# Bonus sums taken in pieces inside the recurrence calls, and part of V's mixing and residual moved there

**Profiler page.** One profiled execution on the slowest core, in us unless ns is written; L12 is line 12 of the kernel. 1 busy time (PEld: TensorE's weight loads), 2 busy tenths in 40 slices (PEclk: granted clock), 3 DMA queues, 4 the chain that ended last, 5 costly groups with the idle time before them and its releaser, 6 DMA issues.

```text
span 2750.6 us, 45512 instructions
## 1 busy us (share of the span) xinstructions
PE 2615.5 (95%) x18123; PEld 2096.2 (76%) x18123; DVE 1685.6 (61%) x1884; ACT 1394.5 (51%) x1689; POOL 80.7 (3%) x113
## 2 busy tenths in 40 slices
PE   7999888999999999889999999988999999998998
PEld 6887567888888886567878878657888887866886
DVE  5545746755555556647665555677776777455675
ACT  4434433635444445334545444574775764455673
POOL 0001000000000001001000000000000000011000
PEclk9999999999999999999999999999999999989999
DMA  5447743545445559443545444303544444523443
GB/s 212 183 176 247 273 135 117 200 182 183 183 169 191 197 188 330 141 153 140 192 182 193 184 169 176 144 1 132 191 175 177 183 183 165 201 92 105 153 183 123
DMA packets 77708, 474.80 MB, mean 173 GB/s; under 512 B 9358, under 2 KB 13564, under 8 KB 27248
## 3 DMA queue, kind: packets, MB, share of 16 engines
q1 hardware_dynamic: 64656, 437.42, 43.2%
q0 software_dynamic: 8288, 30.93, 3.3%
q10 hardware_dynamic: 4608, 4.20, 0.6%
HBM read 463.81 MB, written 2.13 MB: 169 GB/s over the span
## 4 chain that ended last, share of the span: by engine, by line
PE 82%; DVE 7%; DMA 4%; ACT 4%; issue 1%; DVEq 1%; ACTq 0%; POOL 0%; SPq 0%; POOLq 0%
PE ACC L480 72%; PE TP L556 3%; PE MM L480 3%; DMA raw<-wstream 3%; DVE w_lo L1637 2%; PE TP L480 2%; ACT w_hi L1119 1%; DMA ADW<-wada 1%; DVE ST L2147 1%; PE TP L931 1%; ACT XX L1275 1%; DMA PREV<-V 0%; DVE PR L2159 0%; PE TP L740 0%; DVE TM L1921 0%
## 5 line engine op out<-in xcount | busy, mean ns | idle before, releaser
L1637 DVE TENSOR_TENSOR w_lo<-raw,w_hi 128x2048 fp32r<-128x2048 f32 (+2 forms) x371 | 836.1, 2273 | 367.1 <-ACT w_hi L1119 352.3
L1119 ACT ACTIVATE w_hi<-raw 128x2048 fp32r<-128x2048 f32 (+2 forms) x371 | 698.9, 1903 | 382.4 <-DMA raw<-wstream 298.8
L480 PE MATMUL ACC<-w_hi,HA_hi 128*128 128x512 f32 (+1 forms) x2032 | 800.4, 394 | 12.5 <-DVE w_lo L1637 5.6
L480 PE MATMUL ACC<-w_hi,HA_lo 128*128 128x512 f32 (+1 forms) x2032 | 790.8, 389 | 0.0
L480 PE MATMUL ACC<-w_lo,HA_hi 128*128 128x512 f32 (+1 forms) x2032 | 790.5, 389 | 0.0
L480 PEld LDWEIGHTS ACC<-w_hi,HA_hi 128*128 128x128 f32 x2032 | 383.9, 189 | 93.3 <-issue 12.4
L480 PEld LDWEIGHTS ACC<-w_hi,HA_lo 128*128 128x128 f32 x2032 | 383.4, 189 | 80.0
L480 PEld LDWEIGHTS ACC<-w_lo,HA_hi 128*128 128x128 f32 x2032 | 384.0, 189 | 75.4
L480 PE MATMUL ACC<-w_hi,FT_hi 128*128 128x512 f32 x616 | 246.1, 399 | 0.0
L480 PE MATMUL ACC<-w_hi,FT_lo 128*128 128x512 f32 x616 | 244.2, 396 | 0.0
L480 PE MATMUL ACC<-w_lo,FT_hi 128*128 128x512 f32 x616 | 244.1, 396 | 0.0
(11 more groups left out here) (340 smaller groups left out, 2845.5 us busy)
## 6 DMA issues: line engine op xcount, KB each, us to landing
raw<-wstream SPq DMA_DIRECT2D x367, 1024.0 KB, 4.8
ADW<-wada SPq DMA_DIRECT2D x56, 512.0 KB, 3.8
ADW<-wada SPq DMA_DIRECT2D x20, 1024.0 KB, 14.4
BC<-vecs POOLq DMA_DIRECT2D x16, 512.0 KB, 6.0
BIAS<-toe ACTq DMA_DIRECT2D x32, 128.0 KB, 2.9
BC<-mod_scr POOLq DMA_DIRECT2D x6, 512.0 KB, 4.6
MU<-mus POOLq DMA_DIRECT2D x2, 1280.0 KB, 11.3
WA<-lora POOLq DMA_DIRECT2D x2, 1024.0 KB, 9.9
```

The lines of the kernel that those rows point to most:

```text
L480: return pe.matmul(*a, skip_group_check=True, **k)
L1119: act.activation(w_hi[:, s, 0:w], unit[:, 0:w], ACT.Copy).then_inc(sem["hi_ready"], 1)
L1637: dve.tensor_tensor(w_lo[:, s, 0:w], unit[:, 0:w], w_hi[:, s, 0:w].bitcast(F32), ALU.subtract).then_inc(sem["lo_ready"], 1)
```

**Timings so far.**

- median of three runs: 2757.33 us (2753.94 to 2760.58)
- the profiled execution: own time, span: 2752.77 us, 2750.6 us
- TensorE matmul busy: 2615.5 us, 95%
- TensorE weight load busy: 2096.2 us, 76%
- VectorE busy: 1685.6 us, 61%
- ScalarE busy: 1394.5 us, 51%
- GpSimd busy: 80.7 us, 3%
- mean granted TensorE clock: 0.981 of full
- chain that ended last: PE 82%, DVE 7%, DMA 4%, ACT 4%, issue 1%, DVEq 1%

**Computes.**

```python
def token_shift_mix(p, mu):
    prev = jnp.pad(p, ((0, 0), (1, 0), (0, 0)))[:, :-1]
    return p + mu * (prev - p)

def rwkv7_time_mix(p, v_first, w0, w2, a0, a2, k_k, k_a, r_k, gn_g, gn_b, v0, v2):
    # r, k, v are 1024 columns each of the mixed p
    ...
    if v_first is None:
        v_first = v
    else:
        v = v + (v_first - v) * jax.nn.sigmoid(v0 + v_res_down @ v2)
    kk = heads(k * k_k)
    kk = kk / jnp.maximum(jnp.sqrt(jnp.sum(kk * kk, axis=-1, keepdims=True)), 1e-12)
    k = k * (1 + (a - 1) * k_a)
    ...
    _, y = lax.scan(step, state0, (r, decay, k, v, kk, a))   # time major, per head
    ...                                                      # group norm of y
    bonus = jnp.sum(r * k * r_k, axis=-1, keepdims=True) * v
    y = y + bonus.reshape(bsz, t, B_WIDTH)
```

**Modification.** The product for the bonus is no longer taken in `prepare` over the unscaled R and K. It is taken in each call over its own 512 columns of one token tile, from the R and K already scaled (their two factors are inverse to each other), in three steps: times the row r_k, times K, and the sum over each head. The r_k row now lands in a free half of EX, sent for after the second `keys_ready`. V's second half is mixed in the levels of call (0,0), one step to a level. V's residual in layer 1 goes by head halves: for g = 0, tile 0 in `prepare` and tile 1 at the head of call (0,1); for g = 1, both tiles in the levels of call (0,1). TensorE waits for `v_ready` in call (1,0) also. The SyncE queue sends for the first two gate weights ahead of modulation unit 20 instead of 19, and after the third `v_ready` (in call (0,1) of layer 1; it was in (0,0)).

```diff
--- before.py
+++ after.py
@@ -133,7 +133,7 @@
 
 
 ADA_WHOLE = 10
-GATE_AHEAD = 19
+GATE_AHEAD = 20
 
 
 def ada_parts(n):
@@ -314,7 +314,7 @@
         INV = (ACC[1], TPP)
 
         names = ["land0", "land1", "ada_land0", "ada_land1", "ada_land2", "ada_land3",
-                 ... "v_ready", "hi_ready", "lo_ready",
+                 ... "v_ready", "rk_land", "hi_ready", "lo_ready",
                  "unit_done", "acc_ready", "acc_free0", "acc_free1", "tp_ready", "tp_free0", "tp_free1",
                  "tf_ready", "hi_feat", "feat_ready", "xn_ready", "ss_ready", "rs_ready", "sil_ready",
                  "hid_ready", "bc_free", "phase_done", "p_ready", "mix_done", "shift0", "shift1", "zero_ready",
@@ -431,7 +431,7 @@
                 for n in range(ADA_UNITS):
                     if l and n == GATE_AHEAD:
                         eng.wait_ge(sem["ada_used"], ADA_UNITS * l + n + 1 - ADA_SLOTS)
-                        eng.wait_ge(sem["v_ready"], 1)
+                        eng.wait_ge(sem["v_ready"], 3)
                         for u in range(PB_END[l], PB_END[l] + RAW):
                             eng.wait_ge(sem["lo_ready"], u + 1 - RAW)
                             eng.dma_start(raw[:, u % RAW, :], wstream[u]).then_inc(sem[f"land{u % RAW}"], 16)
@@ -796,7 +796,7 @@
                     last.then_inc(sem["u_ready"], 1)
 
                 pe.wait_ge(sem["lg_ready"], c.next("lg_ready"))
-                if l and (g, t) == (0, 1):
+                if (g, t) == (1, 0) or l and (g, t) == (0, 1):
                     pe.wait_ge(sem["v_ready"], c.next("v_ready"))
                 for n in range(8):
                     for ch, tok in enumerate(CHUNKS):
@@ -1808,27 +1808,36 @@
                 dve.drain()
                 tt(whole(AA), whole(AA), whole(KK), ALU.mult)
                 dve.drain()
-                rk = vector()
-                tt(BP[:, :, :], R[:, :, :], both(rk), ALU.mult)
-                dve.drain().then_inc(sem["bc_free"], 1)
-                tt(whole(BP), whole(BP), whole(K), ALU.mult)
-                shift_mix(l, 6)
                 if l:
                     dve.wait_ge(sem["vf_land"], c.next("vf_land", 16))
                     dve.wait_ge(sem["vsig_ready"], c.next("vsig_ready", 2))
-                    v_residual(0)
+                    v_residual(slice(0, 1), 0)
                 scaled_keys(0)
                 scaled_rest(0)
                 dve.drain().then_inc(sem["keys_ready"], 1)
 
-            def v_residual(t, steps=range(3)):
-
+            def v_residual(t, g, steps=range(3)):
+
+                v, first, rate = (cols(z, g)[:, t, :] for z in (V, VF, VSIG))
                 for step in steps:
                     if step < 2:
-                        tt(VF[:, t, :], VF[:, t, :], (V, VSIG)[step][:, t, :], (ALU.subtract, ALU.mult)[step])
+                        tt(first, first, (v, rate)[step], (ALU.subtract, ALU.mult)[step])
                     else:
-                        tt(V[:, t, :], V[:, t, :], VF[:, t, :], ALU.add)
+                        tt(v, v, first, ALU.add)
                     dve.drain()
+
+            def bonus(l, g, t, step):
+
+                of, part = slice(512 * g, 512 * g + 512), EX[:, 0, 0:512]
+                if step == 0:
+                    if (g, t) == (0, 0):
+                        dve.wait_ge(sem["rk_land"], c.next("rk_land", 16))
+                    tt(part, R[:, t, of], EX[:, 1, of], ALU.mult)
+                elif step == 1:
+                    tt(part, part, K[:, t, of], ALU.mult)
+                else:
+                    dve.tensor_reduce(BN[:, t, 8 * g:8 * g + 8], part.rearrange("p (h d) -> p h d", d=HD), AX.X, ALU.add)
+                dve.drain()
 
             def scaled_keys(t):
                 dve.wait_ge(sem["exp_ready"], c.next("exp_ready"))
@@ -1845,17 +1854,22 @@
                 if t == 0:
                     last.then_inc(sem["exp_used"], 1)
 
-            def shift_mix(l, n):
+            def shift_mix(l, n, steps=range(3)):
 
                 p_, w, mu = shifted(l, n)
-                prev, dif = PREV[:, n % 2, :, 0:w], PREV[:, 1, :, :] if n == 6 else DIF[:, :, 0:w]
-                dve.wait_ge(sem[f"shift{n % 2}"], c.next(f"shift{n % 2}", 48))
-                tt(dif, prev, p_, ALU.subtract)
-                dve.drain()
-                tt(dif, dif, MU[:, mu:mu + w].unsqueeze(1).broadcast_to([P, NT, w]), ALU.mult)
-                dve.drain()
-                tt(p_, p_, dif, ALU.add)
-                dve.drain().then_inc(sem["mix_done"], 1)
+                prev = PREV[:, n % 2, :, 0:w]
+                dif = EX[:, 0, :].rearrange("p (t n) -> p t n", t=NT) if n == 6 else DIF[:, :, 0:w]
+                for step in steps:
+                    if step == 0:
+                        dve.wait_ge(sem[f"shift{n % 2}"], c.next(f"shift{n % 2}", 48))
+                        tt(dif, prev, p_, ALU.subtract)
+                        dve.drain()
+                    elif step == 1:
+                        tt(dif, dif, MU[:, mu:mu + w].unsqueeze(1).broadcast_to([P, NT, w]), ALU.mult)
+                        dve.drain()
+                    else:
+                        tt(p_, p_, dif, ALU.add)
+                        dve.drain().then_inc(sem["mix_done"], 1)
 
             def unit_keys():
 
@@ -1894,7 +1908,9 @@
 
                 if (g, t) == (0, 0):
                     scaled_keys(1)
-                    dve.tensor_reduce(BN[:, :, :].rearrange("p t h -> p (t h)"), heads(BP), AX.X, ALU.add)
+                if l and (g, t) == (0, 1):
+                    v_residual(slice(1, 2), 0)
+                    dve.drain().then_inc(sem["v_ready"], 1)
                 if t == 0:
                     dve.drain()
                     dve.memset(S[:, :, :], 0.0)
@@ -1922,10 +1938,20 @@
                            mask(C_LEVEL + CHUNK * j, 4, CHUNK), ALU.mult).then_inc(sem["tm_ready"], 1)
                     if g and j in (2, 3):
                         split(1)
-                    if l and (g, t) == (0, 0) and j < 3:
-                        v_residual(1, (j,))
+                    if (g, t) == (0, 0) and j < 3:
+                        shift_mix(l, 6, (j,))
+                        if l == 0 and j == 2:
+                            dve.drain().then_inc(sem["v_ready"], 1)
+                    if l and (g, t) == (0, 1) and j < 3:
+                        v_residual(slice(0, 2), 1, (j,))
                         if j == 2:
                             dve.drain().then_inc(sem["v_ready"], 1)
+                    if g == 0 and j >= 3:
+                        bonus(l, g, t, j - 3)
+                    if g and j in (0, 1, 4):
+                        bonus(l, g, t, min(j, 2))
+                if g == 0:
+                    bonus(l, g, t, 2)
                 for ch, rows in enumerate(CHUNKS):
                     at = 16 * g + 2 * t + ch
                     gam = GAM[:, at:at + 13:4].unsqueeze(2).broadcast_to([P, 4, CHUNK])
@@ -2449,8 +2475,6 @@
                         pool.dma_start(WA[:, :, :], lora[l]).then_inc(sem["param_land"], 16)
                     if n in (3, 4):
                         vector(row(10 * l + (V_KK if n == 3 else V_KA)))
-                    if n == 6:
-                        vector(row(10 * l + V_RK))
                     pool.wait_ge(sem["p_ready"], c.next("p_ready"))
                     if n >= 2:
                         pool.wait_ge(sem["mix_done"], 7 * l + n - 1)
@@ -2470,6 +2494,8 @@
                 if l:
                     pool.wait_ge(sem["lo_ready"], PB_END[l])
                     pool.dma_start(VF[:, :, :], vfirst_scr).then_inc(sem["vf_land"], 16)
+                pool.wait_ge(sem["keys_ready"], c.next("keys_ready", 2))
+                pool.dma_start(EX[:, 1, :], row(10 * l + V_RK)).then_inc(sem["rk_land"], 16)
                 pool.wait_ge(sem["mix_done"], c.next("mix_done", 7))
                 if not l:
                     pool.dma_start(vfirst_scr, V[:, :, :]).then_inc(sem["v_stored"], 16)
```

More of the change, by code:

```diff
@@ L316, in build @@
         names = ["land0", "land1", "ada_land0", "ada_land1", "ada_land2", "ada_land3",
-                 "ada_land4", "ada_land5", "ada_land6", "ada_land7", "ada_used", "ada_copied", "ada_sum", "gt_ready", "gt_copied", "bc0", "bc1", "kk_ready", "keys_ready", "kk_summed", "v_ready", "hi_ready", "lo_ready",
+                 "ada_land4", "ada_land5", "ada_land6", "ada_land7", "ada_used", "ada_copied", "ada_sum", "gt_ready", "gt_copied", "bc0", "bc1", "kk_ready", "keys_ready", "kk_summed", "v_ready", "rk_land", "hi_ready", "lo_ready",
                  "unit_done", "acc_ready", "acc_free0", "acc_free1", "tp_ready", "tp_free0", "tp_free1",
```

**Outcome.** The kernel needs nearly the same time, 0.3% less.

The kernel after takes 2748.26 us (median of 20 executions, 2740.23 to 2757.46). The kernel before, timed beside it, takes 2755.94 us (20 executions, 2746.81 to 2766.20). The medians differ by 7.7 us. The ratio is 0.997 with a 95% interval of 0.996 to 0.9979, so the kernel is faster by 0.2 to 0.4%, just above the 0.2% from which a change counts. Single executions of either kernel spread over 17 to 19 us, and one pair of traces can therefore not show a gain of this size by its spans.

What follows compares the result with a forecast made beforehand. In layer 1 VectorE was last before the change and TensorE's own queue after it; 4.4 to 5.6 us gained less 0.9 lost, a net of about 4.3 us, gave 2753.0 us, range 2747 to 2758.5 us.

Steps and rivals of the forecast that it cites:

- Who is last in layer 1: Ahead of layer 1's calls: VectorE is last before; afterwards TensorE's queue, its last sums starting at 1112.3 instead of 1116.72 us.
- That not all of what leaves VectorE would count: Ahead of layer 1's first key: some 10 us leave VectorE, but only 4.4 to 5.6 us are gained.
- That layer 0 brings nothing: Layer 0's sums start at 318.90 us with no idle; TensorE's queue is already last, so the removal brings nothing.
- The cost of the steps inside the calls: Steps moved into the calls are nearly free; only the residual piece heading call (0,1) delays layer 1, by about 0.9 us.
- The first two terms: Layer 1's last sums: 4.4 us from starting without idle, and up to 5.6 us with sums at layer 0's shorter length.
- The term for the calls: In layer 1, the residual piece at the head of call (0,1) exceeds its gap and loses about 0.9 us.
- The rival of late transfers and longer levels: First three calls, both layers: fifteen levels each 0.3 us longer, gate weights late, some 9 us cost, 2762 us; slower: 0.12.

**Why the prediction was right, and where its size was off.**

**Who is last in layer 1: right.** The prediction read from the trace that VectorE held up TensorE ahead of the calls of layer 1, and that after the change TensorE's own queue would set the end, with its last sums at 1112.3 us and no idle. They started at 1112.20 us, with none. The main cause of the measured 7.7 us is that the idle of 4.42 us which VectorE's late first key had made for TensorE is gone: with five unread VectorE passes of 10.8 us put back ahead of the first key of layer 1, and all else as changed, TensorE's idle of 4.45 us came back and the kernel took 2761.0 us beside 2757.5 us of the kernel before, a ratio of 1.0011 (0.9989 to 1.0034), so the whole gain was gone.

**That not all of what leaves VectorE would count: right.** VectorE's first key came 10.7 us earlier, but the prediction took TensorE's idle of 4.4 us as the bound. With only the bonus moved, 4.8 us off VectorE instead of 10.7, the kernel could not be told from the whole change (2750.9 us, ratio 0.9961, 0.9944 to 0.9977), and the idle was down to 0.62 us.

**That layer 0 brings nothing: right in the time, not in the stage.** The prediction saw no idle of TensorE ahead of layer 0's sums, and expected nothing. With layer 0 alone changed the time was 2762.3 us, ratio 0.9999 (0.9982 to 1.0015), and with layer 1 alone changed the whole gain was there (2748.0 us, ratio 0.9961, 0.9946 to 0.9977). In the trace of the kernel after, those sums do come 3.1 us earlier. All but 0.4 us of that lead was gone by the end of call (0,0), in which TensorE had one pause of 2.3 us put down to issue and which took 40.8 us for 37.4; at the end of the calls the lead was 1.9 us, and the first 5 us of the gate products behind them ran at the lower clock. Holding layer 0's weights up instead, by a row transferred for nothing, cost nothing that shows in the total either (2750.6 us, ratio 0.9959, 0.9938 to 0.998).

**The cost of the steps inside the calls: right.** The prediction called them nearly free but for the residual piece at the head of call (0,1) of layer 1, at 0.9 us. That piece delayed the mask of the Gram products by 1.1 us, and TensorE shows a new wait of 0.8 us for it. Its three steps (a subtraction, a product and an addition over 512 columns) took 0.69 us each. The Trainium skill, page "VectorE: DVE Perf Modes", section "The TRN2 errata — SBUF-src ops pay a fixed extra latency per instruction", gives (N + 151) / 0.96 ns for an fp32 addition of two tensors, that is 691 ns for 512 columns; the trace agrees, with 0.69 us.

**The size: the term that was mis-sized is what changes inside the calls.** The sum was 4.4 us of idle, up to 1.2 us for faster sums, less 0.9 us in call (0,1), a net of about 4.3 us (its bounds are 3.5 and 4.7), hence 2753.0 us. Measured were 7.7 us and 2748.3 us. The prediction gave its largest chance, 0.50, to a change within 0.2% and 0.38 to a larger gain; the larger gain came.

The first two terms came out near their size. Eight kernels were traced, four with the idle ahead of layer 1's last sums (4.7 us on average) and four with none or 0.6 us of it. From the first product on WA (the low-rank weights, with which the stage ahead of the calls begins) to call (0,1), the four without it are 4.4 us shorter on average (70.6 for 75.0 us). The four sums took 2.91 to 3.13 us without idle for 3.78 us before, a gain of 0.7 to 0.9 us and not the full 1.2 us.

The term for the calls did not. The prediction has only the loss of 0.9 us there, and took the calls as otherwise unchanged. The last three calls were 3.9 us shorter on average in the four traces without the idle (103.0 for 106.9 us), 2.8 us of it less busy time for the same products. It is an average with overlap: for the kernels before and after themselves, these calls took 103.85 and 104.84 us, so their own pair of traces does not show it. More executions do show the clock: its mean over whole executions was 0.980 for the kernel before (31 and 23 executions) and with the unread passes put back (12), and 0.983 for the kernel after (20). Only the unread passes separate the last two kernels, which points to the time of the first key, and not to the new order inside the calls, as what moved the clock.

Over the whole stretch (the sums and the four calls) the averages differ by 8.2 us, 4.6 of idle and 3.7 of busy time, at a granted clock of 0.93 to 0.94 with the idle and 0.95 to 0.98 without. The pair that differs only by the unread passes goes the same way: 183.82 against 173.93 us, that is 9.9 us, of which 4.45 is that idle, 4.25 busy time and 1.2 other waits. The Trainium skill, page "TensorE: Matmul & The Clock Gate", section "What's actually happening", says that "the default state is throttled, and activity releases the throttle"; the traces agree, in that the stretches with the idle have the lower mean clock, between its two levels of 1.2 and 2.4 GHz.

**The rival of late transfers and longer levels: did not come true.** It said that the added steps would lengthen each level of a call by 0.3 us and that the gate weights would come late, some 9 us in all. Two levels of call (0,0) with a VectorE step between them follow each other after 2.62 us in the kernel after (1136.54 and 1139.16 us), as before (1137.27 and 1139.89), and sending for the gate weights later, with nothing else changed, made no difference that shows (2756.7 us, ratio 0.9986, 0.9966 to 1.0006).

**What stays open.** In call (0,1) of layer 1, TensorE has a pause of about 2 us put down to issue in five of the eight traces: the kernel before (2.1 us), only layer 0 changed (2.4 us), the gate weights alone (2.0 us), the unread passes put back (2.1 us) and the bonus alone moved (2.1 us). The kernel after and the two others without idle ahead of the sums have none of that length there. So it is not due to the place of the gate weights, nor to the order of V's steps. What the pause is, and why it goes where the first key comes early enough, no run isolated. In four of the five traces the clock falls at its end or just behind it, in the same call, so it can be one of the links between the idle and the clock in the last three calls. It is not shown how much of the 3.7 us of busy time comes by it, how much from the idle itself, and how much from where the calls happen to fall in time.

**What to carry to other kernels.**

Size a removal by the idle of the engine that waits at that place, and not by the work removed: here 4.8 us off VectorE gave a gain that could not be told from that of 10.7 us, and in the layer where no idle stood nothing came of it that shows. Then look at TensorE's clock and pauses in the work that follows, over several executions: here the gain was 7.7 us for an idle of 4.4 us. One trace of each kernel does not show such a second part, and no factor for another kernel follows from it. To test such a cause, put unread work back on the same engine at the same place: it keeps every other order and transfer as changed.

**What the runs showed of the hardware that was not expected.**

The four sums ahead of the calls of layer 1 took 3.66 to 3.78 us after an idle of 4.4 to 5.4 us, and 2.91 to 3.13 us in the three kernels without idle. In the kernel with only the bonus moved, with 0.62 us of idle, they still took 3.78 us, and the clock had already fallen in the modulation products ahead of that idle (a mean of 0.67) and stayed at its lower level throughout the sums:

```profile
1109.54:1112.30 2.76, 2.76 (x17) 0.43 (x16) 2.69 (x3) 0.49 (x1) 0.00 (x0) 0.67 0.57 190
1112.92:1116.49 3.57, 3.57 (x4) 1.41 (x5) 3.44 (x3) 1.71 (x3) 0.00 (x0) 0.50 0.44 147
```

So the clock had fallen before the idle there, behind TensorE's small products for the decay (32 of them, 128x2 each). All eight traces have such a fall in those products or behind them, those without any idle too. In the kernel before, the windows view shows both falls: in the modulation products at 1108.72, behind those small products (0.53), and again around the end of the idle (0.86 while idle, 0.50 in the sums):

```profile
1108.72:1112.29 3.57, 3.57 (x17) 0.60 (x16) 3.23 (x4) 0.00 (x0) 0.00 (x0) 0.53 0.48 147
1112.29:1116.72 4.43, 0.01 (x3) 0.01 (x1) 4.28 (x5) 1.02 (x1) 0.00 (x0) 0.86 0.42 128
1116.72:1120.29 3.57, 3.57 (x4) 1.41 (x5) 3.43 (x3) 1.71 (x3) 0.00 (x0) 0.50 0.43 135
```

Where TensorE alone is the limit, the clock is paid in full. In the kernel after, layer 0's calls ended 1.9 us earlier than before (460.91 for 462.77 us), with a mean clock of 0.57 over the 12 us around that end. The 257 gate products that follow took 59.56 us at a mean clock of 0.96, for 57.24 us at 1.00 in the kernel before, and the lead was gone.
